# Neighbourhood attention with four probability buffers in steps of two units, and expert weights read in 16 KB pieces

### What is the reference?

```python
def neighbourhood_attention(q, k, v, rpb):      # 12 heads of 64, a grid of 16 rows x 64 columns
    def row_block(r):                           # a window of 8 rows around row r
        ...
        s = jnp.einsum('bjqhd,brjkhd->bhjqrk', q_blk, k_blk) + bias      # outside the window: -inf
        p = jax.nn.softmax(s.reshape(B, H, n_cb, WIN_W, win_h * span), axis=-1)
        o = jnp.einsum('bhjqrk,brjkhd->bjqhd', p, v_blk)

def moe(x, router_w, router_b, w_gate, w_up, w_down):   # 16 experts, the best 2 of a token
    ...
    def expert_block(args):                     # blocks of 128 gathered rows, each of one expert
        xb, e = args
        hb = jax.nn.silu(xb @ w_gate[e]) * (xb @ w_up[e])       # 1024 -> 512
        return hb @ w_down[e]                                   # 512 -> 1024
    y = lax.map(expert_block, ...)
    out = jnp.zeros((N, D)).at[tok_sorted].add(y[dest] * w_sorted[:, None])
```

### What does the change do?

The probabilities get a fourth buffer, outside the block of the other three; the row of zeros moves to another place to make room, and the reciprocals of the sums are written over the sums. TensorE steps through the neighbourhood two units at a time: scores of a pair, the transposes of a pair, half of a group's product with the values. The experts' gate and up weights are read so that a partition holds eight neighbouring rows of the matrix, which is 16 KB in one run of memory where it was eight runs of 2 KB; the down weights are read as before. The transposes of the gathered rows take every eighth column, so that the rows of both factors agree.

```diff
--- before.py
+++ after.py
@@ -700,13 +700,12 @@
     U = len(units)
     PER = 4
     KEYS = WIN_H * GRID_W
-    NP = 3
+    NP = 4
     base = AT_WORK + 104 * KB
-    probs = m.at("na_probs", base, [P, NP, KEYS])
+    probs = [m.at("na_probs", at, [P, KEYS]) for at in (base, base + 2 * KB, base + 4 * KB, AT_WORK + 30 * KB)]
     probsT = [m.at("na_probsT", AT_WORK + 21 * KB, [P, PER, KEYS]), m.at("na_probsT", base + 6 * KB, [P, PER, KEYS])]
     low = m.at("na_low", AT_WORK + 29 * KB, [P, U])
     sums = m.at("na_sums", AT_WORK + 29 * KB + 384, [P, U])
-    inv = m.at("na_inv", AT_WORK + 29 * KB + 768, [P, U])
     s_bank, t_bank, o_bank = (core.bank[0:4], core.bank[4:6], core.bank[6:8])
     GROUPS = len(NA_GROUPS)
     NB = 3
@@ -714,7 +713,7 @@
     def window(r):
         return min(max(r - WIN_H // 2, 0), ROWS - WIN_H)
 
-    zero = m.at("zero_row", AT_WORK + 31 * KB, [P, 256])
+    zero = m.at("zero_row", AT_X + 31 * KB, [P, 256])
     pieces = core.expert_rows.rearrange("(b p) (c n) -> p b c n", p=P, n=256)
     with stage(nc, *[f"bias_loaded{pair}" for pair in range(PAIRS)], "zeroed", "rows_zeroed", "v_shifted", "scores_ready", "biased", "exps_ready",
                "probs_ready", "turned", "turned_copied", "values_ready", "inverted", "rows_copied") as (block, s):
@@ -762,7 +761,7 @@
                 if u >= 2:
                     pe.wait_ge(s["turned_copied"], u - 1)
                 for c in range(KEYS // P):
-                    mm = pe.transpose(t_bank[u % 2][:, c * P:(c + 1) * P], probs[:, u % NP, c * P:(c + 1) * P], core.c["ident"])
+                    mm = pe.transpose(t_bank[u % 2][:, c * P:(c + 1) * P], probs[u % NP][:, c * P:(c + 1) * P], core.c["ident"])
                 mm.then_inc(s["turned"], 1)
 
             def values(g, part):
@@ -800,14 +799,14 @@
                 if part == 1:
                     mm.then_inc(s["values_ready"], 1)
 
-            for i in range(-2, U + 4):
-                if i % 2 == 0 and i + 2 < U:
+            for i in range(-2, U + 6, 2):
+                if i + 2 < U:
                     scores(i + 2)
                 if 2 <= i < U + 2:
                     turn(i - 2)
-                for part in range(2):
-                    if i >= 3 + part and (i - 3 - part) % PER == PER - 1:
-                        values((i - 3 - part) // PER, part)
+                    turn(i - 1)
+                if i >= 6:
+                    values((i - 6) // PER, (i - 6) % PER // 2)
 
         @block.vector
         def _(dve):
@@ -821,22 +820,22 @@
                         dve.wait_ge(s[f"bias_loaded{pair}"], 64)
                     if i >= NP:
                         dve.wait_ge(s["turned"], i - NP + 1)
-                    dve.tensor_tensor_reduce(probs[:, i % NP, :], s_bank[i % 4][:, :],
+                    dve.tensor_tensor_reduce(probs[i % NP][:, :], s_bank[i % 4][:, :],
                                              bias[:, pair % NB, i % 2, d0:d0 + WIN_H, :].rearrange("p r c -> p (r c)"),
                                              1.0, 3.0e38, ALU.add, ALU.min, low[:, i:i + 1]).then_inc(s["biased"], 1)
                 if i >= 1:
                     u = i - 1
                     dve.wait_ge(s["exps_ready"], u + 1)
-                    dve.reciprocal(inv[:, u:u + 1], sums[:, u:u + 1]).then_inc(s["inverted"], 1)
+                    dve.reciprocal(sums[:, u:u + 1], sums[:, u:u + 1]).then_inc(s["inverted"], 1)
                     dve.wait_ge(s["inverted"], u + 1)
-                    dve.tensor_scalar(probs[:, u % NP, :], probs[:, u % NP, :], inv[:, u:u + 1], None, ALU.mult).then_inc(s["probs_ready"], 1)
+                    dve.tensor_scalar(probs[u % NP][:, :], probs[u % NP][:, :], sums[:, u:u + 1], None, ALU.mult).then_inc(s["probs_ready"], 1)
 
         @block.scalar
         def _(act):
-            for i in range(U + 4):
+            for i in range(U + 6):
                 if i < U:
                     act.wait_ge(s["biased"], i + 1)
-                    act.activation(probs[:, i % NP, :], probs[:, i % NP, :], ACT.Exp, bias=low[:, i:i + 1], scale=-1.0,
+                    act.activation(probs[i % NP][:, :], probs[i % NP][:, :], ACT.Exp, bias=low[:, i:i + 1], scale=-1.0,
                                    accum_out=sums[:, i:i + 1]).then_inc(s["exps_ready"], 1)
                 if 2 <= i < U + 2:
                     u = i - 2
@@ -847,8 +846,8 @@
                     turned = t_bank[u % 2][:, :].rearrange("p (c s q) -> p c s q", s=2, q=HEAD)
                     act.activation(probsT[g % 2][:, u % PER, :].rearrange("p (c s q) -> p c s q", s=2, q=HEAD),
                                    turned if u % 2 == 0 else turned[:, :, ::-1, :], ACT.Copy).then_inc(s["turned_copied"], 1)
-                if i >= 4 and (i - 4) % PER == PER - 1:
-                    g = (i - 4) // PER
+                if i >= 6 and (i - 6) % PER == PER - 1:
+                    g = (i - 6) // PER
                     pair, rows = g // GROUPS, NA_GROUPS[g % GROUPS]
                     every = rows[1] - rows[0]
                     act.wait_ge(s["values_ready"], g + 1)
@@ -1480,14 +1479,15 @@
 
     slots = [[core.mem.at(f"w_{part}{i}", AT_WORK + (48 * i + 16 * j) * KB, [P, HT if part == "down" else KT, D if part == "down" else BANK])
               for j, part in enumerate(("gate", "up", "down"))] for i in range(2)]
-    srcs = [rows_of(core.io[f"exp_w_{part}"][layer].rearrange("e k n -> (e k) n")) for part in ("gate", "up", "down")]
-    return slots, srcs, [KT, KT, HT]
+    srcs = [core.io[f"exp_w_{part}"][layer].rearrange("e (k p) n -> e p k n" if part == "down" else "e (p k) n -> e p k n", p=P)
+            for part in ("gate", "up", "down")]
+    return slots, srcs
 
 
 def load_expert(sp, parts, e, loaded):
-    slots, srcs, n_k = parts
+    slots, srcs = parts
     for j in range(3):
-        sp.dma_start(slots[e % 2][j][:, :, :], srcs[j][:, e * n_k[j]:(e + 1) * n_k[j], :]).then_inc(loaded[e % 2][j], 16)
+        sp.dma_start(slots[e % 2][j][:, :, :], srcs[j][e]).then_inc(loaded[e % 2][j], 16)
 
 
 def moe(nc, core, layer, x, xT, turned, following=None):
@@ -1776,7 +1776,7 @@
 
                 pe.wait_ge(s["rows_gathered"], (i + 1) * 16)
                 for k in range(KT):
-                    mm = pe.transpose(x_bank[k // 4][:, (k % 4) * P:(k % 4 + 1) * P], rows[:, k * P:(k + 1) * P], core.c["ident"])
+                    mm = pe.transpose(x_bank[k // 4][:, (k % 4) * P:(k % 4 + 1) * P], rows[:, k:D:KT], core.c["ident"])
                 mm.then_inc(s["rows_turned"], 1)
 
             def enter(dst, e, part, cols, half_way=None):
```

### What does the profiler show before the change?

How to read it: one execution, slowest core, us unless ns; L and a number is a source line. 1 busy time by engine, 2 the same in 40 slices (tenths; PEclk the granted TensorE clock), 3 DMA queues, 4 the chain that set the end, 5 groups by cost and what they waited for, 6 DMA issues and landing times. The chain is left out here.

```text
span 3608.2 us, 49602 instructions
## 1 busy us (share of the span) xinstructions
PE 3245.7 (90%) x18967; PEld 2575.4 (71%) x18967; DVE 1947.7 (54%) x3622; ACT 1381.8 (38%) x2540; POOL 408.0 (11%) x319
## 2 busy tenths in 40 slices
PE   7998987899989989949699998799889989988999
PEld 6894465788867767737488887589655678975557
DVE  5526665756647725685556555723256543325654
ACT  2007731656652033432156555500254420024442
POOL 0100020223330000020023223100100000001000
PEclk9999999899999999979799999899789999988999
DMA  6519023778876300012368767511000221110012
GB/s 210 178 41 278 12 105 118 272 268 331 336 277 184 106 20 1 1 59 93 113 236 333 304 232 284 196 31 48 16 1 1 100 94 31 37 28 1 1 37 116
DMA packets 251459, 462.71 MB, mean 128 GB/s; under 512 B 45331, under 2 KB 120423, under 8 KB 250857
## 3 DMA queue, kind: packets, MB, share of 16 engines
q1 hardware_dynamic: 232809, 392.65, 31.2%
q0 software_dynamic: 18432, 67.12, 4.9%
HBM read 383.67 MB, written 73.33 MB: 127 GB/s over the span
## 5 line engine op out<-in xcount | busy, mean ns | idle before, releaser
L1790 PE MATMUL psum<-high_in,e_rowsT_high 128*128 128x256 f32 (+1 forms) x1080 | 330.2, 324 | 5.4 <-DVE e_rowsT_low L174 5.4
L1791 PE MATMUL psum<-high_in,e_rowsT_low 128*128 128x256 f32 (+1 forms) x1080 | 326.3, 320 | 0.0
L174 POOL TENSOR_TENSOR low_down<-w_down,high_out 128x1024 fp32r<-128x1024 f32 x64 | 192.6, 3026 | 315.4 <-ACT high_out L1868 315.4
L1790 PEld LDWEIGHTS psum<-high_in,e_rowsT_high 128*128 128x128 f32 x1080 | 206.6, 191 | 22.3 <-issue 6.1
L1791 PEld LDWEIGHTS psum<-high_in,e_rowsT_low 128*128 128x128 f32 x1080 | 206.9, 192 | 16.2
L174 DVE TENSOR_TENSOR low_gate<-w_gate,high_in 128x1024 fp32r<-128x1024 f32 x128 | 147.9, 1218 | 6.5 <-ACT high_in L1868 6.5
L3612 DVE CUSTOM_DVE_ANT_0 mla_probs<-psum,mla_mask 128x512 f32<-128x512 f32 (+2 forms) x192 | 96.9, 554 | 99.9 <-PE psum L3477 99.7
L174 DVE TENSOR_TENSOR low_up<-w_up,high_in 128x1024 fp32r<-128x1024 f32 x128 | 147.9, 1217 | 0.0
L1868 ACT ACTIVATE high_in<-w_gate 128x1024 fp32r<-128x1024 f32 x128 | 124.8, 1058 | 60.2 <-issue 60.2
L1868 ACT ACTIVATE high_out<-w_down 128x1024 fp32r<-128x1024 f32 x128 | 124.8, 1050 | 21.0 <-DMA w_down<-in_exp_w_down 21.0
L1795 PE MATMUL psum<-low_up,e_rowsT_high 128*128 128x256 f32 x720 | 130.3, 283 | 0.0
(11 more groups left out here) (602 smaller groups left out, 7796.2 us busy)
## 6 DMA issues: line engine op xcount, KB each, us to landing
w_gate<-in_exp_w_gate SPq DMA_DIRECT2D x32, 2048.0 KB, 10.1
w_up<-in_exp_w_up SPq DMA_DIRECT2D x32, 2048.0 KB, 14.9
w_down<-in_exp_w_down SPq DMA_DIRECT2D x32, 2048.0 KB, 21.7
ada<-in_ada_w SPq DMA_DIRECT2D x24, 1024.0 KB, 7.8
expert_rows<-e_out POOLq DMA_DIRECT2D x47, 512.0 KB
expert_rows<-zero_row SPq DMA_DIRECT2D x33, 512.0 KB, 7.3
token_rows<-x SPq DMA_DIRECT2D x32, 512.0 KB, 2.6
x<-token_rows SPq DMA_DIRECT2D x24, 512.0 KB, 6.7
```

What stands on the lines that cost most here:

```text
L174: return eng.tensor_tensor(low, whole, high, ALU.subtract)
L1790: pe.matmul(dst, rows_high[:, k, :], w_high[:, k, cols], start=(k == 0), stop=False)
L1791: pe.matmul(dst, rows_low[:, k, :], w_high[:, k, cols], start=False, stop=False)
```

### What were the times without the change?

| | us |
|---|---|
| median of three runs | 3612.36 (3609.34 to 3613.21) |
| the profiled execution | 3609.83, its span 3608.2 |
| TensorE matmuls busy | 3245.7 (90% of the span) |
| VectorE busy | 1947.7 (54%) |
| ScalarE busy | 1381.8 (38%) |
| GpSimd busy | 408.0 (11%) |

### Faster or slower?

About level: a run takes 0.42% less time than it did.

The kernel takes 3594.62 us (median of seven runs, 3590.32 to 3607.81) against 3612.36 us before (3609.34 to 3613.58): a ratio of 0.9958, 95% interval 0.9948 to 0.9968. It is faster by 0.4%, clear of the noise. The profiled execution took 3593.15 us, its span 3591.5 us, 16.7 us less than the span before.

The account below looks back on a forecast made before the run. The prediction took ScalarE as the neighbourhood's next limit and TensorE as the experts' limit. It summed 3612 - 20 (neighbourhood) - 1 (expert weights) + 5 (strided transposes) = 3596 us, 8 times in 10 between 3582 and 3614.

Parts of the forecast that it names:

- The pace of a unit: Neighbourhood stage: a unit falls from 1.70 to 1.35 to 1.45 us, 96 x 0.3 = 29 us less on the path.
- ScalarE's own sum of 5.2 us: Neighbourhood stage: exponentials 1.21 us apart plus one 0.38 us copy, 4 x 1.21 + 0.38 = 5.2 us a group.
- The wait for the tables behind the zeroing: Neighbourhood stage: second-half tables queue behind zeroing until about 359 us; the 48th unit waits, leaving 20 of 29 us.
- The expert weights: Experts: TensorE is busy 98.6%, so weights landing sooner release nothing that ends last; about 1 us gained.
- The transposes of every eighth column: Experts: gathered rows read 32 bytes apart, 47 blocks at 1.04 us per eight; a tenth slower costs 5 us.
- the way to slower: Experts: strided reading doubles the transposes, 47 x 1.04 = 49 us against 20 gained, 3641 us; slower by over 0.2%: 0.08.

### Why was the prediction right in its time, and where a step missed?

The prediction was 3596 us, and the kernel takes 3594.6 us. The main cause of the gain is the one forecast. In the neighbourhood stage, where a unit is one grid row of a pair of heads and a group four units, VectorE's adds waited for transposes to free one of three buffers; and, which the prediction did not say, TensorE then stood still itself, as its next scores waited for those adds. With the change TensorE has no gap but at a late table (busy 40.00 of 40 us where it was 37.2, and a pair's transposes run as one piece), a group takes 6.13 us in place of 6.81, and the stage ends 12.2 us earlier in the profiled execution. The neighbourhood's part of the change alone brought the kernel to 0.9936 (0.9919 to 0.9954) of its time, the expert weights alone to 0.9988 (0.9977 to 0.9999).

The nearness of the total is in part luck. The neighbourhood was forecast to give 20 us and gave 12.2; the experts were forecast to lose 5 - 1 = 4 us and gained 2.9; the rest, 1.6 us, came from stretches that nobody edited.

The terms, one by one:

- **The pace of a unit: the step that missed.** The prediction took ScalarE as the next limit, 1.3 us a unit, and expected 1.35 to 1.45 us. It measured 6.13 / 4 = 1.53 us, so that 24 groups gain 24 x 0.68 = 16.3 us ahead of any wait, where 29 were forecast. TensorE was the next limit: scores, transposes and value products of four units start one after another over 6.14 us without a gap. With part of the value products left out a group took 5.13 us; with ScalarE's sums and the scaling of half of the columns left out it stayed at 6.13 us. ScalarE's own sum of 5.2 us was near: at 5.13 us a group it was busy for 39.59 of 40 us, though TensorE, busy for 39.92, was then as full. TensorE's own sum could have been had from the trace of before, where it stood still once in a group:

```profile
380.87 1.09 PE L756 MATMUL psum<-na_kT,na_qT 64*64 64x512 f32 x8 [0.46 <-DVE na_low L824]
...
387.69 1.09 PE L756 MATMUL psum<-na_kT,na_qT 64*64 64x512 f32 x8 [0.46 <-DVE na_low L824]
```

Its work was 6.82 - 0.46 = 6.36 us of each group, far above ScalarE's 5.2. A fourth buffer alone, with TensorE's order of work unchanged, brought the group to 6.28 us; steps of two units alone, with three buffers, to 6.16.

- **The wait for the tables behind the zeroing.** The prediction let the first unit of the fourth pair come near 350 us (its add had come at 364.14) and wait until about 359, at a cost of some 9 us of a 29 us gain. The wait came, but of 3.25 us, since the units were slower than forecast; the granted clock was 0.71 in the window behind it. With the neighbourhood's part alone it was 2.08 us, the clock behind it stayed at 1.00, and the stage was 15.0 us shorter. With fewer value products, 5.13 us a group, the wait was 11.0 us, near the 9 forecast for a faster pace. So a pace forecast too fast and a wait forecast too long partly cancelled: 20 us forecast for the stage, 12.2 to 15.0 measured.
- **The expert weights: about 1 us forecast, 2.9 us measured** in the joined kernel's trace, in the first experts stage alone. The prediction held that weights that land sooner release nothing, as TensorE was busy for 98.6 of 100 us there. But the 1.4% left was not out of reach: ScalarE's wait for the down weights shrank from 21.0 to 6.9 us over both layers, TensorE shows 99.59 us in the same window of time, and with the expert weights alone that stage was 4.0 us shorter. In the second layer the wait shrank from 7.4 to 3.3 us and the stage gained nothing; why is open.
- **The transposes of every eighth column: 5 us forecast, about 1 us measured.** Eight take 1.06 us in place of 1.04; 47 x 0.02 = 0.9 us. The loads of the weights into TensorE did get slower, 193 ns in place of 140 (median), or 8 x 0.053 = 0.42 us for the eight, and nearly all of it is hidden. So the way to slower, strided reading that doubles the transposes, did not open. The Trainium skill, "SBUF — State Buffer", in the section on the DMA port swizzle, says that an access to a new 16-byte line pays a penalty; the 193 ns agree with that, the time of the stage hardly feels it.
- **What no term held.** The stretch behind the second experts stage is 3.9 us shorter in the profiled execution, and no line of it was edited. It was 3.7 us shorter with the neighbourhood's part alone, 4.4 with the fourth buffer alone and 1.6 with the expert weights alone, but 0.3 us longer with three buffers and steps of two. Fifteen runs of the unchanged kernel lie up to 10.8 us apart (3608.88 to 3619.66 us), so that one trace of each kernel cannot tell whether the change has a part in it. The granted clock differs.

That clock, in the windows of the kernel before and then of the one after, some 13 us earlier:

```profile
2500.00:2600.00 100.00, 90.07 (x494) 73.98 (x492) 22.81 (x43) 22.41 (x29) 6.72 (x8) 0.81 0.10 25
```

```profile
2487.00:2587.00 100.00, 89.56 (x516) 74.99 (x515) 24.11 (x48) 22.57 (x29) 6.92 (x8) 0.85 0.09 25
```

What moves this clock was not tried. Whether the expert weights still add their 4 us to a kernel that has the new neighbourhood stays open too: the joined kernel was timed at 0.9958 and the neighbourhood alone at 0.9936, against different runs of before, and their intervals meet.

### What carries over to other kernels?

When a stage has no full engine, add up each engine's own row of work from the starts in the timeline, TensorE's too (or take its idle time off the length of a turn), before saying which will be full once the waits are gone; the largest sum is what the stage will come to, here TensorE's 6.1 us and not ScalarE's 5.2. Two edits that both only close gaps of one engine do not add up: here a fourth buffer and steps of two units, 12.0 and 13.9 us alone, 15.0 together. And a faster stage comes sooner to the transfers it needs, here bias tables queued behind the writes of zeros: look where they land before counting the whole gain.

### What did the runs show of the hardware?

- Loading 128 columns into TensorE that lie 32 bytes apart took 193 ns (median) where neighbouring columns took 140, in the joined kernel and with the expert weights alone; eight transposes took only 0.02 us more. The tile of the gathered rows in the kernel after (ns least/median/most):

```profile
L1779 PEld LDWEIGHTS psum<-consts,e_rows x376: 185/193/230, 643.0 to 2224.1; 128*128 128x128 f32 x188
L1779 PE MATMUL psum<-consts,e_rows x376: 273/277/479, 643.0 to 2224.3; 128*128 128x128 f32 x188
```

- The issue of a transfer of 2 MB on SyncE took 5.02 us (median) behind two transfers in pieces of 2 KB, and 0.43 us behind two in pieces of 16 KB, though its own pieces had not changed.
